# Hybrid conv, pool, mLSTM and MoE block: in the chain after the first MoE, GpSimd adds four lower rows, scales the tiles and waits for the last store; four vector loads wait for it too

## The edit

GpSimd takes over the sums of the first four lower rows: VectorE makes only the product (`lower_part`, in place in the gathered row), GpSimd adds it to x (`lower_sum`), and VectorE's upper sum waits for that (lo_add). Two of these sums stand before GpSimd's store of the last block and two behind it. GpSimd then waits itself for that store, and `gather` no longer waits for `done`. After the six upper gathers GpSimd scales the six tiles, which ACT did. ACT waits for its own `done`. SP's item 20, and so 21 to 23 behind it, waits for the last block's store.

```diff
+        lo_rdy, lo_add, LO = pl_u, bp_rdy, KD
...
             for n in range(16, 24):
                 sp.wait_ge(moe["used"], nb * PAIRS + (n - 16 + 4))
+                if n == 20:
+                    sp.wait_ge(moe["yst"], nb * 16 + 16)
                 item_load(n)
...
+            def lower_sum(t, j):
+                x_ = CH[2]["xt"][x_place(2, j)]
+                pool.wait_ge(lo_rdy, LO + t + 1)
+                pool.tensor_tensor(x_, x_, CH[2]["y"][1][t], ALU.add).then_inc(lo_add, 1)
...
+                for t, j in tiles_of(2)[0:2]:
+                    lower_sum(t, j)
                 pool.wait_ge(m["ye"], nb + 1)
                 pool.dma_start(buf_v[:, bass.ds(nb, 1), :].rearrange("p a d -> p (a d)"), yy).then_inc(m["yst"], 16)
+                for t, j in tiles_of(2)[2:SUMS]:
+                    lower_sum(t, j)
+                pool.wait_ge(m["yst"], nb * 16 + 16)
+                pool.sem_inc(pool_s, 1)
...
-                if n == 2:
-                    pool.wait_ge(moe["done"], 1)
-                else:
+                if n == 4:
                     pool.wait_ge(un["copied"], NX * PAIRS)
...
             gather(2)
+            for t, j in tiles_of(2):
+                pool.wait_ge(rs_rdy, t + 1)
+                pool.tensor_scalar(CH[2]["h"][j % 2], CH[2]["xt"][x_place(2, j)], rs[:, j % 2:j % 2 + 1], None, ALU.mult
+                                   ).then_inc(h_rdy, 1)
...
-            def scaled(n, t, j):
-
-                act.wait_ge(rs_rdy, t + 1)
-                go(CH[n]["h"][j % 2], CH[n]["xt"][x_place(n, j)], ACT.Copy, scale=rs[:, j % 2:j % 2 + 1]).then_inc(h_rdy, 1)
...
-                    if n == 2:
-                        scaled(n, t, j)
...
                 go(ss[:, 0:1], ones[:, 0:1], ACT.Copy).then_inc(m["done"], 1)
+                act.wait_ge(m["done"], 1)
...
+                def lower_part(t, j):
+                    y = ch["y"][1][j - tl[0][1]]
+                    return v.scalar_tensor_tensor(y, y, wsel[:, 1, t:t + 1], m[2 if t < CT else 5], ALU.mult, ALU.mult)
...
                     link(v.scalar_tensor_tensor(y, y, wsel[:, k, t:t + 1], m[2 if t < CT else 5], ALU.mult, ALU.mult))
+                    if k == 0 and t < SUMS:
+                        v.wait_ge(lo_add, LO + t + 1)
                     return v.tensor_tensor(x_, x_, y, ALU.add)
...
-                        link(choice(1, t, j))
+                        if nn == 2 and t < SUMS:
+                            lower_part(t, j).then_inc(lo_rdy, 1)
+                        else:
+                            link(choice(1, t, j))
...
+SUMS = 4
```

## The program it belongs to

```python
buf = jnp.zeros((P, D), h.dtype).at[dest].set(h[tok_s])
out = lax.map(expert_block, (buf.reshape(nb, MOE_BLOCK, D), block_e)).reshape(P, D)
return jnp.zeros((N, D), h.dtype).at[tok_s].add(out[dest] * w_s[:, None].astype(h.dtype))
...
x_ctx = x_ctx + mod_ctx[5] * y[:n_ctx].reshape(x_ctx.shape)
x_lat = x_lat + mod_lat[5] * y[n_ctx:].reshape(B, S, D)
...
h_lat = modulate(rmsnorm(x_lat, g_mix[l]), mod_lat[0], mod_lat[1])
```

## Where the time went without the edit

| | before |
|---|---|
| median of three runs | 2466.89 us (2464.94 to 2468.25) |
| span of the profiled execution, first to last instruction | 2466.4 us |
| TensorE busy | 2322.3 us, 94% |
| VectorE busy | 1626.5 us, 66% |
| ScalarE busy | 946.6 us, 38% |
| GpSimd busy | 434.0 us, 18% |
| mean granted TensorE clock | 0.972 of full speed |

### Profiler output for the unedited kernel

The page is one execution under the profiler, slowest core; times in us unless marked ns, Lnnn a source line. Parts: engine busy times, 40 slices in busy tenths (PEclk is TensorE's granted clock), DMA queues, the critical chain, the costliest instruction groups (busy, mean ns, idle before and its releaser), DMA issues.

```text
span 2466.4 us, 42712 instructions
## 1 busy us (share of the span) xinstructions
PE 2322.3 (94%) x16387; PEld 1553.6 (63%) x16388; DVE 1626.5 (66%) x2005; ACT 946.6 (38%) x1167; POOL 434.0 (18%) x461
## 2 busy tenths in 40 slices
PE   6999989999999999999969999999999899999985
PEld 2555534557788888888847887666645455555542
DVE  2899985447888888888875661677534633454544
ACT  3000013115777777777754232466421111111111
POOL 0633432220000000000020000211000223233323
PEclk9999989999999999999989999999998899999997
DMA  9111085539999999999992133212543989999997
GB/s 341 57 48 55 34 303 162 175 127 408 422 422 388 392 393 380 386 386 396 344 345 81 68 124 103 87 55 74 192 154 144 386 321 375 406 421 420 420 420 312
DMA packets 154320, 649.12 MB, mean 263 GB/s; under 512 B 27866, under 2 KB 42874, under 8 KB 99458
## 3 DMA queue, kind: packets, MB, share of 16 engines
q1 hardware_dynamic: 126912, 578.45, 59.8%
q0 software_dynamic: 16192, 57.53, 6.4%
q10 hardware_dynamic: 11138, 12.07, 1.4%
HBM read 595.13 MB, written 52.86 MB: 263 GB/s over the span
## 4 chain that ended last, share of the span: by engine, by line
PE 80%; DMA 9%; DVE 4%; issue 3%; ACT 2%; POOL 1%; SPq 1%; DVEq 0%; ACTq 0%; POOLq 0%
PE ps L970 77%; DMA arena<-in_w_dram 4%; DMA arena<-in_w_in_ab_dram 1%; DVE arena L2377 1%; PE ps L1212 1%; DMA xs_d<-arena 1%; ACT arena L1616 1%; PE ps L1190 1%; PE ps L1196 1%; DMA wx<-in_w_dram 1%; DMA arena<-h_d,uix 1%; PE ps L1059 0%; DMA buf_d<-arena 0%; POOL arena L769 0%; SPq L447 0%
## 5 line engine op out<-in xcount | busy, mean ns | idle before, releaser
L970 PE MATMUL ps<-arena 128*32 128x256 f32 (+5 forms) x10296 | 1191.1, 408 | 38.6 <-ACT arena L1616 11.0
L970 PEld LDWEIGHTS ps<-arena 128*32 128x32 f32 (+1 forms) x10296 | 652.9, 129 | 523.6 <-issue 315.4
L2430 DVE TENSOR_TENSOR wl<-wx,wh 128x2048 fp32r<-128x2048 f32 x228 | 511.6, 2286 | 24.1 <-ACT wh L1616 24.1
L1616 ACT ACTIVATE arena<-ps 128x256 f32<-128x256 f32 (+5 forms) x389 | 176.3, 478 | 865.6 <-PE ps L970 624.8
L1616 ACT ACTIVATE wh<-wx 128x2048 fp32r<-128x2048 f32 x228 | 432.6, 1915 | 84.0 <-PE ps L970 73.7
L2377 DVE COPY arena<-arena 128x2048 f32<-128x2048 f32 x180 | 223.1, 1300 | 272.5 <-PE ps L970 227.4
L970 PE MATMUL ps<-wh,xT 128*128 128x512 f32 x1184 | 380.4, 395 | 5.5 <-DVE xT L2436 3.3
L970 PEld LDWEIGHTS ps<-wh,xT 128*128 128x128 f32 x1184 | 223.2, 188 | 58.1 <-DVE xT L2436 3.7
L2499 DVE SCALAR_TENSOR_TENSOR arena<-arena,par 128x768 f32<-128x768 f32 x232 | 241.1, 1114 | 0.0
L970 PE MATMUL ps<-wl,xT 128*128 128x512 f32 x608 | 240.2, 395 | 0.0
L970 PE MATMUL ps<-wh,gT 128*128 128x512 f32 x608 | 199.4, 399 | 0.0
(11 more groups left out here) (362 smaller groups left out, 2269.8 us busy)
## 6 DMA issues: line engine op xcount, KB each, us to landing
wx<-in_w_dram SPq DMA_DIRECT2D x228, 1024.0 KB, 8.6
arena<-in_w_dram SPq DMA_DIRECT2D x192, 1024.0 KB
arena<-in_w_ada_dram SPq DMA_DIRECT2D x40, 1024.0 KB, 9.2
craw<-in_w_in_c_dram SPq DMA_DIRECT2D x8, 2048.0 KB, 9.8
buf_d<-arena POOLq DMA_DIRECT2D x1, 14848.0 KB, 57.5
arena<-buf_d POOLq DMA_DIRECT2D x19, 512.0 KB, 10.7
buf_d<-arena POOLq DMA_DIRECT2D x19, 512.0 KB, 7.9
arena<-in_w_in_ab_dram SPq DMA_DIRECT2D x8, 1024.0 KB, 12.7
```

The costliest lines, as they stand in the source:

```text
L970: return pe.matmul(bank_ap, lhsT, rhs, start=first, stop=last)
L1616: return act.activation(out_, in_, f, **kw)
L2430: v.tensor_tensor(wl[:, g], wx[:, g], whs[g % NH].bitcast(F32), ALU.subtract).then_inc(m["low"], 1)
```

## Measured

Slower: a run takes 0.57% more time than it did.

The changed kernel takes 2480.45 us (median of 4, 2477.94 to 2482.74), the kernel before 2467.57 us in the same comparison (median of 4). The ratio is 1.0057, 95% interval 1.0044 to 1.0070: 11 to 17 us slower, 12.9 by the medians. The forecast was 2480.4. The total came out as forecast, but of the two terms of its sum one was 6 us too large and the other had the wrong sign, so the parts have to be read.

The account below looks back on a forecast made before the run. TensorE, busy 94% of the span, was taken to bound the kernel, so only its pauses count. Held loads +14.5 and the loop -1.0 gave +13.5 on 2466.4, 2479.9, plus 0.5 for the median: 2480.4 us; range 2470 to 2487.

Parts of the forecast that it names:

- Start of the lower rows: VectorE starts the lower rows 0.8 us earlier, at 1255.1, as held loads free the gathers; bounds nothing to 3.18.
- Two sums before the store: GpSimd's two sums take 2.9 us each; last block's store starts at 1263.0, takes 5.3, lands at 1268.3 against 1267.09.
- Two sums behind it: Two more GpSimd sums run beside the store, 1263.5 to 1269.3; upper gathers start about 1269.4; no cost on the path.
- The held loads: Items 20 to 23, issued at the store's landing, take 20 us beside the gathers; first transpose moves by +14.5 us.
- TensorE idle for less than 20 us between mods(19) and mods(20): Sign in the profile after, at TensorE's wait for the held vector loads, that would show the forecast wrong.
- The loop of tiles: Transpose 0 to 4 falls from 15.25 to 14.3 us with GpSimd scaling at 1.9; gain 1.0, bounds 3 gained, 2 lost.
- tiles 0 and 1 are long scaled by then: Before the first transpose, at 1293.8 when mods(23) ends, scaling of the first two tiles holds nothing up.
- R1: VectorE keeps GpSimd's first sum from ending until 1261.6, five products in; +18.6 us, 2485.5; chance 0.2.
- R2: Held loads and gathers don't share evenly: loads take 13.3 us, mods(20) released near 1282; +6.8, 2473.7; chance 0.14.
- R3: Not slower: store lands at 1263.7, unshared loads by 1277, loop of transposes at its floor; 2467; chance 0.12.
- R4: Last block's store, behind two sums, is still 8.5 us long, landing at 1271.5; +16.7, 2483.6; chance 0.06.

Follow-up runs that it names:

- f4: Kernel before with items 20 to 23 held for the last store and VectorE also waiting for it before the lower rows; store took 5.1 us, no total given.
- f1: Kernel before with only the four sums on GpSimd and its own wait for the store; loads free, scaling on ScalarE; ratio 1.0003.
- e2: Kernel before with only the wait of items 20 to 23 for the last store added; 2473.07 us, ratio 1.0035.
- e4: Changed kernel with all six lower sums back on VectorE, none on GpSimd; 2479.58 us, ratio to before 1.0066.
- f2: Kernel before with only the scaling on GpSimd and its own wait for the store; loads free, sums on VectorE; 2473.22 against 2467.51, ratio 1.0024.
- g1: Changed kernel with ScalarE's copy of a vector moved from behind tile 0's square to behind tile 1's; ratio to before 1.0044.
- e1: Changed kernel with items 20 to 23 no longer waiting for the last store; 2474.17 against 2464.63 before, ratio 1.0041.
- e3: Changed kernel with the scaling of tiles back on ScalarE; ratio to before 1.0055.
- f3: Kernel before with only item 23 held until the last store has landed, 20 to 22 free; ratio 0.9994.
- g2: Kernel before with only item 23 held for the last store and GpSimd waiting for that store itself; 2464.72 us, ratio 0.9998.

## Looking back

### Why the forecast came out, step by step

**Start of the lower rows, 0.8 earlier forecast.** Not shown either way. VectorE began 3.2 earlier in the first profile of after, but 2.4 earlier in the second of before as well. Over all traces it began 0.8 to 3.8 us before the block's end with the loads free and 1.3 to 4.1 with four held (f4 apart, where it was made to wait). The holding cannot be told from the spread.

**Two sums before the store.** 3.3 each against 2.9. The store was issued at +3.9 and +6.1, not +6.3. It landed 3.0 after its issue, not 5.3, at +6.9 and +9.1, not +11.6. The forecast had no row for a store behind a sum, and took 5.3 from one of 5.1. The packets (f4) show that the 2 us between are a tail at the store's end, absent in all four traces that have the sums and the hold, and not a delay at its start. Why it is absent there stays open.

**Two sums behind it.** Forecast at no cost. f1 shows none beyond its interval. In the changed kernel they even helped the loads, since the gathers came 3.8 us after the landing and not the 1.1 of the forecast.

**The held loads, 20 us.** Measured from the store's landing to mods(20): 16.2 and 16.5. The mechanism held: nothing on the queues while SP waits, then the loads beside the gathers, even shares while both run. In after, one stretch of 1 us before the gathers' packets come, and one behind:

```profile
q1 hardware_dynamic: 110, 0.41, 99.1%
...
q0 software_dynamic: 50, 0.20, 50.8%
q1 hardware_dynamic: 50, 0.20, 49.6%
```

The Trainium skill ("DMA: Bandwidth & Descriptors", section "Queues, rings and completion order") says that each transfer engine takes turns between the queues that have work, packet by packet; the rows agree, 50 packets each. The size was off for two reasons. The gathers started behind the second pair of sums, so that the loads had the queues alone for their first 7 us. And even with gathers 0.5 to 1.2 us behind the landing, as forecast, the loads took 18.4 to 18.9 (e2, e4, f4), not 20. With the store landed 2.5 and 4.7 us before its forecast, mods(20) stood at +23.1 and +25.6, not +31.7. The first transpose moved by +6.2 and +10.7 against the matching profile of before, +8.4 on average, where +14.5 was forecast.

The prediction had named TensorE idle for less than 20 us between mods(19) and mods(20) as a sign that it is wrong. The first profile of after has 19.06, the second 21.52. By its own sign the large term failed in one of the two.

**The loop of tiles, -1.0 forecast.** Wrong in sign: 18.0 against 15.25, +2.7. Two parts of the step failed. The scaling takes 2.85 to 3.85, not 1.9; I had put it near the fill, and it is near the sum. And "tiles 0 and 1 are long scaled by then" was wrong for tile 1. ScalarE's copy of a vector stands between the squares of tiles 0 and 1 and waits for mods(23); with the loads held it kept tile 1 back. In after:

```profile
1290.19 0.38 ACT L1632 ACTIVATE arena<-ps 128x256 f32<-128x256 f32 x1 [6.04 <-PE ps L986]
1290.47 1.05 ACT L1632 ACTIVATE arena<-arena 128x1024 f32<-128x1024 f32 x1
```

The square (the second row) could start only then. f2 has the scaling without this wait, 16.3; g1 has the changed kernel without it, 15.4. e2 has the wait with ScalarE's scaling and takes 15.6, so the wait is dear only together with the slower scaling. The forecast had asked what is queued behind SP's wait and not what is queued behind TensorE's on ScalarE.

**Sum.** Forecast +14.5 - 1.0 = +13.5. Shown, as the mean of two pairs of traces: +8.4 + 2.7 + 0.2 = +11.4, and 12.9 by the times. The load term was 6 too large, the loop term 3.7 too low. The two errors nearly cancel: that the total came out at 2480.4 is luck, and only the direction and the large cause are the prediction's.

**What the sum did not see.** It took the loads as the one path, with spare time everywhere else. Without them the changed kernel is still 1.0041 (e1). Alone, holding gives 1.0035, scaling 1.0024, the sums 1.0003, which is nothing that the measurement can tell. The traces of e1 and of e2 put the first transpose at +28.1 and +31.2, so either path alone would have been late.

**The rivals.** R1, VectorE keeping GpSimd out until its products end, did not happen in any run: the first sum began within 0.1 us of its product and two took 6.6 to 6.7. What happened is the reverse: VectorE's products grew from 1.28 to as much as 3.35. R2's 13.3 us for the loads was not reached; half of the way to it was, for another reason. But mods(20) came where R2's sign had put it, at 1282 (+25.3) against +23.1 and +25.6, and the first transpose moved by +8.4 where R2 had +7.8: this step came out nearer to R2 than to the forecast. R3 needed the store landed at about +7 with the loads back 13.3 later; the first half came true in one profile, the second did not. R4 fell with the profile of after: the store took 3.0 behind the sums, and 5.1 in e2 with quiet queues and no sums.

### What to carry to other kernels

Before holding a transfer back to make room for another, look at what the queues do in the meantime. Here the queues stood empty for 8 us for a store 2 to 3 us shorter (e2), and 4 MB came back as TensorE's wait; holding only the last of the four costs nothing that the measurement can tell. A wait added on one engine has to be followed one engine further: who is in order behind the one that now waits. And an operation moved to an idle engine counts by its own duration wherever its result is waited for, here 2.85 to 3.85 us in place of 1.15.

### What the runs showed of the hardware

- With quiet queues the packets of a 0.5 MB store issued by GpSimd began 1.1 us behind the issue, with VectorE busy or idle and behind a GpSimd sum or not. It landed after 5.1 us without the sums (e2, e4, f4) and after 3.0 behind them (after, its repeat, e3, g1); the difference is a tail of 6 to 10 of its 144 packets.
- With vector loads at work the store's packets began 3.6 to 3.8 us behind the issue in three traces (before, its repeat, f2) and 1.1 to 1.5 in three (f1, f3, g2). Why was not tried.
- A GpSimd sum of 1024 columns took 3.0 to 3.3 us beside VectorE; scaling as many by a column took 2.85 alone and 3.85 beside a VectorE product. Beside VectorE that is no faster than the sum, though it reads one tile instead of two.
- GpSimd's own wait for the store let the gathers start 1.2 us behind the landing (e4, f2, g2), the signal over ScalarE 0.5 (both profiles of before, e2). Why was not tried.
